# The convolution's input chunks and most of each output projection with high and low activations as one 512-column operand

## What was changed

The convolution's input chunks go to pairs of banks (0,1), (2,3), (4,5) with one 512-column and one 256-column matmul per product in place of three of 256. ScalarE copies the second halves of both banks to `second`, and VectorE adds the first halves to it before the gate, the taps and the product. In each output projection three of four chunks are made in the same way, and VectorE adds the two halves to h in two steps; one chunk keeps its three matmuls and its single bank. The banks of the gate between the two blocks (PLE) move to make room. The diff is cut:

```diff
 ACC, TURN, SUMS = 0, 4, 7
-OUT_BANKS = (0, 1, 2, 3)
-NSA_OUT_BANKS = (4, 3, 2, 0)
+W_OUT_BANKS = ((0, 1), (2, 1), (6, 1), (0, 0))
+CONV_OUT_BANKS = ((6, 1), (0, 1), (2, 1), (6, 0))
+NSA_OUT_BANKS = ((3, 1), (6, 1), (0, 1), (2, 0))
+CONV_BANKS = ((0, 1), (2, 1), (4, 1))
 HID = {"ffn1": 0, "ffn2": FF, "mlp0": 2 * FF, "mlp1": 2 * FF + MF}
...
         ident = cst("ident", P)
+        halves = lambda b, a: bank[:, b[0]:b[0] + b[1] + 1:b[1], a * S:a * S + S]
         flat = lambda t: t[:, :, :].rearrange("p a b -> p (a b)")
...
+            def conv_second(j, i):
+                act.wait_ge(chunk_used, i * 3 + (c0 + j + 1))
+                if not isinstance(i, int) or j == 2:
+                    act.wait_ge(drained, i * 3 + (DRAIN["conv"] + (0, -1, 1)[j]))
+                nc.scalar.activation(second[:, j % 2, :, :], halves(CONV_BANKS[j], 1), ACT.Copy).then_inc(conv_sec, 1)
             def conv_turn(i):
-                if not isinstance(i, int):
-                    nxt_in(c0, 0, i, 3)
-                nxt_in(c0, 1, i, 3)
-                act.wait_ge(conv_full, i + 1)
-                nc.scalar.activation(y_h[:, bass.ds(i * 2, 2), :], y_f[:, bass.ds(i * 2, 2), :], ACT.Copy).then_inc(op_hi, 1)
-                nxt_in(c0, 2, i, 3)
+                for j in range(3):
+                    conv_second(j, i)
+                    if j == 2:
+                        act.wait_ge(conv_full, i + 1)
+                        nc.scalar.activation(y_h[:, bass.ds(i * 2, 2), :], y_f[:, bass.ds(i * 2, 2), :],
+                                             ACT.Copy).then_inc(op_hi, 1)
+                    if j > 0 or not isinstance(i, int):
+                        nxt_in(c0, j, i, 3)
...
-            def update_piece(scale, j, bk):
+            def update_piece(j, banks):
                 hj = h[:, 2 * j:2 * j + 2, :]
-                V.scalar_tensor_tensor(out=hj, in0=two(bank[:, bk, :]), scalar=scale, in1=hj, op0=ALU.mult,
-                                       op1=ALU.add).then_inc(h_upd, 1)
-            def project_out(stage, following, d_h, d_l, banks=OUT_BANKS):
+                if banks[1] == 0:
+                    V.tensor_tensor(hj, hj, two(bank[:, banks[0], :]), ALU.add).then_inc(h_upd, 1)
+                    return
+                st.done(V.tensor_tensor(hj, hj, halves(banks, 0), ALU.add))
+                V.tensor_tensor(hj, hj, halves(banks, 1), ALU.add).then_inc(h_upd, 1)
+            def project_out(stage, following, d_h, d_l, banks):
...
                     dve.wait_ge(chunk_used, c + j + 1)
-                    update_piece(1.0, j, banks[j])
+                    update_piece(j, banks[j])
                     if j >= 1:
...
+            def whole_conv(j, i):
+                dve.wait_ge(conv_sec, i * 3 + (j + 1))
+                V.tensor_tensor(t_ab[:, :, :], halves(CONV_BANKS[j], 0), second[:, j % 2, :, :],
+                                ALU.add).then_inc(drained, 1)
+                dve.wait_ge(drained, i * 3 + (DRAIN["conv"] + j + 1))
             def conv_turn(i):
-                st.n = i * 8 + n
+                st.n = i * 11 + n
                 for j in range(2):
-                    dve.wait_ge(chunk_used, i * 3 + (c0 + j + 1))
-                    st.done(V.tensor_tensor(t_ab[:, j, :], bank[:, TURN + j, 0:S], t_m[:, :], ALU.mult))
-                    V.tensor_tensor(v_pad[:, j, 2:S + 2], t_ab[:, j, :], bank[:, TURN + j, S:2 * S],
-                                    ALU.mult).then_inc(drained, 1)
-                    dve.wait_ge(drained, i * 3 + (DRAIN["conv"] + j + 1))
+                    whole_conv(j, i)
+                    st.done(V.tensor_tensor(t_ab[:, 0, :], t_ab[:, 0, :], t_m[:, :], ALU.mult))
+                    st.done(V.tensor_tensor(v_pad[:, j, 2:S + 2], t_ab[:, 0, :], t_ab[:, 1, :], ALU.mult))
                     for k in range(3):
...
                         nxt_in(c0, j, i, 3)
-                dve.wait_ge(chunk_used, i * 3 + (c0 + 3))
-                V.tensor_tensor(t_ab[:, :, :], two(bank[:, TURN + 2, :]), r_two, ALU.mult).then_inc(drained, 1)
-                dve.wait_ge(drained, i * 3 + (DRAIN["conv"] + 3))
+                whole_conv(2, i)
+                st.done(V.tensor_tensor(t_ab[:, :, :], t_ab[:, :, :], r_two, ALU.mult))
                 V.tensor_tensor(y_f[:, bass.ds(i * 2, 2), :], t_ab[:, :, :], hid_f[:, :, :],
...
+            def out_tile(banks, s, t, k, x, start, stop):
+                if banks[1] == 0:
+                    return product(bank[:, banks[0], t * S:(t + 1) * S], s, k * 256 + t * P, P, x[:, k, :, :],
+                                   start and t == 0, stop, skip_group_check=True)
+                return wide(bank[:, banks[0] + t * banks[1], :], s, k * 256 + t * P, P, x[:, k, :, :], start, stop)
+            def out_chunk(banks, s, x):
+                for t in range(2):
+                    for k in range(KT):
+                        last = out_tile(banks, s, t, k, x, k == 0, k == KT - 1)
+                last.then_inc(chunk_used, 1)
             def two_pairs(c, banks, x, pieces, cut, between=None):
...
                                 for k in range(KT // n * p, KT // n * (p + 1)):
-                                    last = product(bank[:, banks[j], t * S:(t + 1) * S], (c + j) % RING,
-                                                   k * 256 + t * P, P, x[:, k, :, :], k == 0 and t == 0, k == KT - 1,
-                                                   skip_group_check=True)
+                                    last = out_tile(banks[j], (c + j) % RING, t, k, x, k == 0, k == KT - 1)
                         if b == n:
...
             c = C["w_out"]
-            two_pairs(c, (0, 1), x_hl, "merged", 2)
+            two_pairs(c, W_OUT_BANKS, x_hl, "merged", 2)
             for j in range(2, 4):
                 arrived(c + j + 1)
-                pair((c + j) % RING, j, x_hl).then_inc(chunk_used, 1)
+                if j == 3:
+                    pe.wait_ge(h_upd, UPD["ffn2"] - UPDATES + 1)
+                out_chunk(W_OUT_BANKS[j], (c + j) % RING, x_hl)
...
             project("ple_gate0", [0], y_hl, "ple")
-            sum_squares(6, 3)
+            sum_squares(6, 6)
             arrived(C["ple_proj"] + 1)
...
                 for k in range(2):
-                    last = product(bank[:, 4 + o // 2, (o % 2) * S:(o % 2) * S + S], C["ple_proj"] % RING,
+                    last = product(bank[:, 1 + o // 2 * 2, (o % 2) * S:(o % 2) * S + S], C["ple_proj"] % RING,
                                    k * D + o * P, P, x_hl[:, k, :, :], k == 0, k == 1)
...
                     pe.wait_ge(ms_ready, NO["ple"] + 1)
-                pair(PLE_GATE[j] % RING, j, y_hl).then_inc(chunk_used, 1)
+                pair(PLE_GATE[j] % RING, 2 * j, y_hl).then_inc(chunk_used, 1)
...
             c = C["conv_in"]
-            two_pairs(c, (TURN, TURN + 1), x_hl, "mix0", 3, between=lambda: sum_squares(7))
+            two_pairs(c, CONV_BANKS, x_hl, "mix0", 3, between=lambda: sum_squares(7))
             arrived(c + 3)
-            pair((c + 2) % RING, TURN + 2, x_hl).then_inc(chunk_used, 1)
+            out_chunk(CONV_BANKS[2], (c + 2) % RING, x_hl)
             with pe.Fori(1, 4) as i:
...
                     pe.wait_ge(drained, i * 3 + (DRAIN["conv"] + j - 2))
-                    pair((c + j) % RING, TURN + j, x_hl).then_inc(chunk_used, 1)
+                    out_chunk(CONV_BANKS[j], (c + j) % RING, x_hl)
             c = C["conv_out"]
-            two_pairs(c, (0, 1), y_hl, "conv", 3)
+            pe.wait_ge(drained, DRAIN["conv"] + 10)
+            two_pairs(c, CONV_OUT_BANKS, y_hl, "conv", 3)
             for j in range(2, 4):
                 arrived(c + j + 1)
-                pair((c + j) % RING, j, y_hl).then_inc(chunk_used, 1)
+                if j == 3:
+                    pe.wait_ge(h_upd, UPD["mlp0"] - UPDATES + 1)
+                out_chunk(CONV_OUT_BANKS[j], (c + j) % RING, y_hl)
             feed_forward("mlp0", x_hl, 8)
...
                     for k in range(KT // n * p, KT // n * (p + 1)):
-                        last = product(bank[:, NSA_OUT_BANKS[j], t * S:(t + 1) * S], c % RING, k * 256 + t * P, P,
-                                       y_hl[:, k, :, :], k == 0 and t == 0, k == KT - 1, skip_group_check=True)
+                        last = out_tile(NSA_OUT_BANKS[j], c % RING, t, k, y_hl, k == 0, k == KT - 1)
                 if p == n - 1:
...
                 arrived(c + 1)
-                pair(c % RING, NSA_OUT_BANKS[j], y_hl).then_inc(chunk_used, 1)
+                out_chunk(NSA_OUT_BANKS[j], c % RING, y_hl)
             feed_forward("mlp1", x_hl, 10)
...
             mm(bank[:, SUMS, 0:S], ones[:, :], sq[:, 0, :], start=True, stop=False)
```

More of the change, by code:

```diff
@@ L220, in program @@
         merged_done = sem("merged_done")
+        conv_sec = sem("conv_sec")
         ple_sig = sem("ple_sig")
@@ L1205, in _ @@
                 nxt(c + 1)
-            project_out("w_out", "ffn2", y_h, y_l)
+            project_out("w_out", "ffn2", y_h, y_l, W_OUT_BANKS)
```

(10 more changed lines are left out.)

## The program it belongs to

```python
h = h + FFN_RES_WEIGHT * swiglu(rms_norm(h, ffn2_norm), ...)   # first block
...
def short_conv_mixer(h, w_in, conv_w, w_out):
    S = h.shape[1]
    b_gate, c_gate, u = jnp.split(h @ w_in, 3, axis=-1)
    v = c_gate * u
    vp = jnp.pad(v, ((0, 0), (CONV_WIDTH - 1, 0), (0, 0)))
    conv = sum(conv_w[k] * vp[:, k:k + S] for k in range(CONV_WIDTH))
    return (b_gate * conv) @ w_out
...
# second_block, per layer, x is (1, 256, 1024) in float32
    h = rms_norm_2(x, norm_mix[layer])
    if layer < N_A_LAYERS:
        x = x + short_conv_mixer(h, a_w_in[layer], a_conv_w[layer], a_w_out[layer])
    else:
        x = x + nsa_mixer(h, b_w_qg[i], b_w_o[i], shared, rel_bias)
    x = x + squared_relu_mlp(rms_norm_2(x, norm_mlp[layer]), mlp_w1[layer], mlp_w2[layer])
```

## Where the time went without the edit

| | |
|---|---|
| time, median of 3 (range) | 1212.1 us (1211.89 to 1212.76) |
| profiled execution | 1208.83 us, its span 1207.0 us |
| PE busy | 1192.6 us, 99% |
| DVE busy | 861.1 us, 71% |
| ACT busy | 646.8 us, 54% |
| granted TensorE clock | 0.998 |
| conv. input, 641.3 to 658.6 us | PE 17.30, DVE 13.29, ACT 6.15 us busy |

### One profiled run, no edit

How to read it: one execution, slowest core, us unless ns; L and a number is a source line. 1 busy time by engine, 2 the same in 40 slices (tenths; PEclk the granted TensorE clock), 3 DMA queues, 4 the chain that set the end, 5 groups by cost and what they waited for, 6 DMA issues and landing times.

```text
span 1207.0 us, 19811 instructions
## 1 busy us (share of the span) xinstructions
PE 1192.6 (99%) x7931; PEld 1066.7 (88%) x7931; DVE 861.1 (71%) x1188; ACT 646.8 (54%) x868; POOL 216.9 (18%) x106
## 2 busy tenths in 40 slices
PE   8999999999999999999999999999999999999997
PEld 6888889988899888888999988888899879888886
DVE  6887666788767787766778777665688776766553
ACT  6655545465655665544643555544446774655441
POOL 0444300000000244310000025510000330454000
PEclk9999999999999999999999999999999999999999
DMA  8555545953335455555545555555567205555540
GB/s 301 189 210 179 205 175 179 277 208 106 105 139 185 159 210 190 185 199 181 179 163 179 194 189 208 182 202 181 201 246 268 82 1 175 210 179 203 180 170 36
DMA packets 31570, 217.55 MB, mean 180 GB/s; under 512 B 3584, under 2 KB 3856, under 8 KB 6272
## 3 DMA queue, kind: packets, MB, share of 16 engines
q1 hardware_dynamic: 30144, 210.85, 49.6%
q0 software_dynamic: 1344, 5.53, 1.6%
HBM read 215.30 MB, written 4.22 MB: 182 GB/s over the span
## 4 chain that ended last, share of the span: by engine, by line
PE 93%; DVE 3%; DMA 2%; ACT 1%; issue 0%; SPq 0%; DVEq 0%; ACTq 0%
PE bank L1514 38%; PE bank L1515 19%; PE bank L1507 9%; PE bank L1508 9%; PE bank L1509 9%; DMA raw<-weights 1%; DVE w_hl L792 1%; PE bank L1891 1%; PE bank L1603 1%; DMA h<-x_t 1%; PE bank L1605 1%; PE bank L1604 1%; ACT w_hl L405 1%; PE bank L1789 1%; PE bank L1777 0%
## 5 line engine op out<-in xcount | busy, mean ns | idle before, releaser
L792 DVE TENSOR_TENSOR w_hl<-raw,w_hl 128x2048 fp32r<-128x2048 f32 x194 | 444.0, 2289 | 117.5 <-ACT w_hl L405 116.5
L405 ACT ACTIVATE w_hl<-raw 128x2048 fp32r<-128x2048 f32 x195 | 370.4, 1902 | 116.7 <-PE bank L1515 50.8
L1514 PE MATMUL bank<-x_hl,w_hl 128*128 128x512 f32 x864 | 301.2, 394 | 1.8 <-DVE w_hl L1010 0.9
L1514 PE MATMUL bank<-hidden,w_hl 128*128 128x512 f32 x832 | 288.6, 393 | 0.0
L361 POOL TENSOR_TENSOR hidden<-hid_f,hidden 128x256 fp32r<-128x256 f32 (+1 forms) x76 | 188.1, 2474 | 525.3 <-ACT hidden L488 309.7
L1515 PE MATMUL bank<-x_hl,w_hl 128*128 128x256 f32 x864 | 240.5, 278 | 0.0
L1515 PE MATMUL bank<-hidden,w_hl 128*128 128x256 f32 x832 | 231.0, 278 | 0.0
L1514 PEld LDWEIGHTS bank<-x_hl,w_hl 128*128 128x128 f32 x864 | 161.9, 187 | 39.7 <-DVE w_hl L792 1.2
L1514 PEld LDWEIGHTS bank<-hidden,w_hl 128*128 128x128 f32 x832 | 155.9, 187 | 35.8
L1507 PE MATMUL bank<-x_hl,w_hl 128*128 128x256 f32 x576 | 164.6, 286 | 0.1
L1508 PE MATMUL bank<-x_hl,w_hl 128*128 128x256 f32 x576 | 162.9, 283 | 0.0
(11 more groups left out here) (360 smaller groups left out, 1598.6 us busy)
## 6 DMA issues: line engine op xcount, KB each, us to landing
raw<-weights SPq DMA_DIRECT2D x197, 1024.0 KB, 4.9
bias_skew<-bias_rows POOLq DMA_DIRECT2D x1, 3072.0 KB, 27.7
gate_or_bias<-bias_skew POOLq DMA_DIRECT2D x1, 2048.0 KB, 10.7
h<-x_t SPq DMA_DIRECT2D x2, 512.0 KB, 6.4
raw<-weights SPq DMA_DIRECT2D x2, 512.0 KB, 8.3
out_t<-out_g SPq DMA_DIRECT2D x4, 256.0 KB, 2.5
con<-consts SPq DMA_DIRECT2D x1, 769.5 KB, 13.5
heads<-p_t POOLq DMA_DIRECT2D x1, 256.0 KB, 2.7
```

Of the source, the lines that this page charges most:

```text
L405: nc.scalar.activation(dst, src, ACT.Copy).then_inc(hi_split, 1)
L792: V.tensor_tensor(w_lo[:, s, :], raw[:, s, :], w_hi[:, s, :].bitcast(F32), ALU.subtract).then_inc(lo_split, 1)
L1514: mm(out_, w_hi[:, s, c:c + m], x, start=start, stop=False, **kw)
```

## Forecast, written ahead of the run

The prediction took TensorE, busy 99% of the span, to bound the kernel, with VectorE nearly the limit in the convolution's input. 7.4 us late, about 2 absorbed, left +5.5; projections returned about 1.3, giving 1216.3 us, range 1209 to 1221.

## Timing with the edit

Change in run time: +0.44%.

The median goes from 1211.91 to 1217.97 us (5 runs each); the ratio is 1.0044 with a 95% interval of 1.0027 to 1.0062, so the kernel is slower by 3.3 to 7.5 us (6.06 us by the medians). The profiled execution took 1217.26 us with a span of 1215.4 us at a granted clock of 0.998.

What follows compares the result with a forecast made beforehand.

Steps and rivals of the forecast that it cites:

- TensorE's gain is small: Matmuls overlap, so each wide product saves only 0.0135 us; 4.5 us in all, 2.6 us in the convolution's input.
- VectorE's turn: Convolution's input, three chunks: 16.8 us plus three 0.69 us sums with 0.17 us gaps, less 0.3 us, about 19.1 us.
- No slack, and the pace follows VectorE: Convolution's input: VectorE, 16.8 us against 17.3 us of matmuls, has nothing to spare; each turn takes 1.8 us longer.
- The rival: Convolution's input: sums fit VectorE's waits for ScalarE, TensorE keeps the pace, 4.5 us won, 1207.6 us; chance of faster 0.2.
- The sum: Convolution's input and tail: 2 us plus 3 x 1.8 us, 7.4 us late, about 2 us absorbed, leaving +5.5 us.
- The 1.8 us: Convolution's input: lengthening of each of the three turns after the first, once the stage follows VectorE's 19.1 us turn.

## Afterwards

### Why the prediction held, and which sizes were off

**The main cause.** In the convolution's input VectorE splits the weights, makes the gate, the taps and the product, and needs 16.4 us for an undisturbed turn of three chunks, against about 17.3 us of matmuls. The change gives it three more sums of 128x512, each 0.72 us from its start to the next start, so its turn becomes 16.4 + 3 x 0.72 = 18.6 us; 18.59 to 18.62 us were measured. TensorE's matmuls of a turn became a little shorter meanwhile, and it now waits for the low parts of the weights: 6.3 us in five waits in this stage and the projection behind it, where the same view showed none before. Three runs settle it. With the wide matmuls and ScalarE's copies kept and only the sums left out, the kernel took 1209.82 us in place of 1217.97 us. With the convolution's input put back and the wide output projections kept, it took 1211.18 us. With three idle sums per turn added to that kernel, and nothing else, it took 1217.30 us.

**TensorE's gain is small (right in kind, too large).** The prediction took the gain from the starts of matmuls, 0.36 us for three of 256 columns against 0.346 us for the wide pair, and not from their durations, which overlap; it expected 2.6 us in the input stage and 1.3 us in the three projections (its 0.0135 us per product make 1.9 us for their nine chunks; 1.3 us is the share of two projections). Without the sums the input stage fell from 69.89 to 68.25 us, by 1.64 us. The projections won 0.31 us, 0.25 us and, with the input put back, 0.32 us (22.72 against 23.04 us), together 0.88 us. In these projections the mis-sized term is the pace of the wide pair: it ran at about 0.353 us and not at 0.3467 us. The gain of 48 pairs at 0.353 us is 48 x 0.007 = 0.34 us per projection, close to what was seen; in the run without the sums the convolution's projection ran at 0.3467 us and won 0.66 us. In the input only the first 28 pairs ran at the slower pace, which takes 0.19 us; two waits for the weights' low parts, 0.5 us together, took more of the gain. A page of the Trainium skill, "TensorE: Matmul & The Clock Gate" (section "Wait — 56ns, not 53.3ns?"), puts a fixed cost of about 2.5 ns on each matmul beyond its columns, so that one matmul fewer would give 2.5 ns per product, an estimate from that page. These traces do not agree: a product gains 13 ns at the faster pace of the pair and 7 ns at the slower one.

**VectorE's turn (right in kind, off in its parts).** Predicted was 19.1 us from 16.8 us, with 0.17 us of gap after each sum and 0.3 us saved because later steps read SBUF in place of the banks. All three parts were off. The turn chosen before held one gap of 0.52 us where other turns have 0.15 to 0.26 us:

```profile
641.91 0.35 DVE L1258 TENSOR_SCALAR hid_f<-v_pad,par 128x256 f32<-128x256 f32 x1 [0.52 <-DVE v_pad L1250]
```

Undisturbed the turn is 16.4 us. The next step starts 0.72 us after a sum's start, with hardly a gap. And nothing was saved: the multiplication by the squared factor took 0.42 us from the bank and 0.42 to 0.43 us from SBUF. The Trainium skill, "Perfetto Trace Analysis" (section "Optimizing Scalar/DVE Operations"), gives VectorE a higher access cost on PSUM, about 125 ns against 60 ns for SBUF. The 256-column steps of this trace, both with a second operand in SBUF, do not show it.

**No slack, and the pace follows VectorE (right).** In the kernel before, the split of the sixth chunk's weights ran from 633.29 to 635.58 us (the prediction has 635.50, which is the start of VectorE's next step) and ended just as TensorE reached that chunk; the prediction concluded that any time added to VectorE moves the stage. TensorE's rows there show steps of 0.39 and 0.22 us where 0.12 us is usual:

```profile
635.32 0.28 PE L1509 MATMUL bank<-x_hl,w_hl 128*128 128x256 f32 x1
635.71 0.38 PE L1507 MATMUL bank<-x_hl,w_hl 128*128 128x256 f32 x1
635.93 0.28 PE L1508 MATMUL bank<-x_hl,w_hl 128*128 128x256 f32 x1
```

In the changed kernel TensorE's stalls are 18.6 us apart, VectorE's turn. The rival, that the sums fit into VectorE's waits for ScalarE, failed: such waits, about 1.05 and 0.96 us, stand in every turn before and after, and the sums did not shorten them. In the order in which the kernel issues its steps they belong to one chain (product, high part, low part, then ScalarE's next split).

**The sum (close, partly because errors offset each other).** Predicted for the input stage and its tail was +5.5 us: 2 us in the first turn and 1.8 us in each of three more, 7.4 us, less about 2 us that the first output chunks absorb. Measured was +5.80 us (+4.57 in the stage, +1.23 in the projection behind it). The last step of VectorE's last turn in the stage, before:

```profile
681.41 0.69 DVE L1270 TENSOR_TENSOR y_hl<-y_f,y_hl  x1 [1.03 <-ACT y_hl L666]
```

And after:

```profile
691.88 0.69 DVE L1291 TENSOR_TENSOR y_hl<-y_f,y_hl  x1 [1.03 <-ACT y_hl L677]
```

Counted from the stage's first matmul (606.23 and 608.66 us), this step comes 83.22 - 75.18 = 8.0 us later than before; the same step of the first turn comes 2.0 us later. VectorE thus lost about 2 us in each turn (1.8 to 2.1 us). Of the 8.0 us, 5.80 us are left after the projection, and about 2.2 us were absorbed. The 1.8 us came from a turn that was taken too long, 19.1 us, set against TensorE's 17.3 us: for TensorE a turn became 18.6 - 17.3 = 1.3 us longer, for VectorE, which had 16.4 to 16.8 us before, about 2 us. With the projections' smaller gain the stages touched sum to +5.24 us, where +4.2 us had been predicted. The total is 1217.97 us against 1216.3 us predicted.

**The busy share.** TensorE is busy 99% before and 98% after, so its share says nothing of which engine is next. What told it was the pace of VectorE's own turn, read start to start, set against TensorE's. The Trainium skill's page "Perfetto Trace Analysis" (section "Optimization Strategies") advises to work on the engines that block the critical path when the matmul engine waits for them; the 1209.82 us without the sums agree with it.

### What to carry to other kernels

Before giving a second engine work so that TensorE has less, compare the two engines' times for one turn of the loop, start to start, with the waits inside each engine's own chain counted in: VectorE showed 13.0 busy us in 16.4 us of turn and still had under 1 us to spare against TensorE. Read what a matmul costs from the starts of its neighbours; three matmuls of 0.28 us each, or one of 0.39 and one of 0.28 us, here differ by 0.007 to 0.013 us per product. A change that is worth 2 us on the bounding engine (2.0 us by the stages; 1211.18 to 1209.82 us in the medians, less than their spread) does not pay for 2.2 us more per turn on the engine behind it.

### What the runs showed of the hardware that was not expected

The wide pair has two paces at the same granted clock of 1.00, and in the five traces it keeps one until the stream of matmuls is interrupted. The first feed-forward's second half has the same 176 pairs in both kernels, with no wait for weights in it; on the timeline of the kernel before it runs from its first matmul to the next stage's first as follows:

```profile
135.31 0.39 PE L1514 MATMUL bank<-hidden,w_hl 128*128 128x512 f32 x1
...
196.32 0.28 PE L1507 MATMUL bank<-x_hl,w_hl 128*128 128x256 f32 x1
```

And on the timeline of the changed kernel:

```profile
136.87 0.40 PE L1535 MATMUL bank<-hidden,w_hl 128*128 128x512 f32 x1
...
199.05 0.29 PE L1528 MATMUL bank<-x_hl,w_hl 128*128 128x256 f32 x1
```

That is 61.01 us, 0.3466 us per pair, against 62.18 us, 0.3533 us per pair. The later feed-forward stages ran at 0.3467 us in all five traces once past their first chunk. Over the whole unbroken stream in which these rows lie, 463 pairs and so 462 steps from pair to pair, it is 160.16 us (35.81 to 195.97) against 163.25 us (35.45 to 198.70). These 3.09 us, less the 0.36 us by which the stream started earlier in the changed kernel, account for the 2.74 us by which the two profiled executions differ ahead of the change. The code of this stage is the same in all five kernels: the one with the input put back and the one with the sums alone had 62.18 us here, the one without the sums 61.01 us. With one trace of each kernel it is not shown whether the pace goes with the execution or with the program. Repeated runs of one kernel spread over 7 to 9 us in the experiments (1207.07 to 1214.53 us with the input put back), more than the change is worth. What sets the pace was not tried and stays open.
